# GpSimd computes the root of a row's norm ahead of the rope of the row before it

**Trace summary.** The page is one execution under the profiler, slowest core; times in us unless marked ns, Lnnn a source line. Parts: engine busy times, 40 slices in busy tenths (PEclk is TensorE's granted clock), DMA queues, the critical chain, the costliest instruction groups (busy, mean ns, idle before and its releaser), DMA issues.

```text
span 1688.7 us, 31471 instructions
## 1 busy us (share of the span) xinstructions
PE 1603.4 (95%) x13068; PEld 1534.2 (91%) x13068; DVE 1081.2 (64%) x1067; ACT 761.1 (45%) x995; POOL 470.2 (28%) x413
## 2 busy tenths in 40 slices
PE   5989998799999999999899999999999997999997
PEld 5989997699999999999789999976999996699997
DVE  7698769866555665564566555635655665476555
ACT  5424350154434543447554343655444355654432
POOL 6999627610000100016530000564100023510000
PEclk9999996799999999999999999989999997999999
DMA  6535540055555555554435555450555552045552
GB/s 220 211 124 199 199 151 1 1 175 175 178 198 189 172 199 199 180 192 149 152 102 178 199 188 196 140 184 1 175 197 179 196 174 76 25 168 199 181 198 75
DMA packets 39012, 265.74 MB, mean 157 GB/s; under 512 B 4352, under 2 KB 6400, under 8 KB 7328
## 3 DMA queue, kind: packets, MB, share of 16 engines
q1 hardware_dynamic: 37808, 261.41, 45.0%
q0 software_dynamic: 1136, 3.38, 0.8%
HBM read 263.70 MB, written 1.06 MB: 157 GB/s over the span
## 4 chain that ended last, share of the span: by engine, by line
PE 78%; DVE 10%; POOL 7%; issue 2%; ACT 2%; DMA 0%; DVEq 0%; SPq 0%; POOLq 0%; ACTq 0%
PE ps L539 72%; POOL tsq L284 2%; PE ps L829 2%; PE ps L819 2%; DVE gst L1455 2%; DVE wlo L1275 2%; DVE xlo L1281 1%; PE ps L807 1%; POOL trr L377 1%; DVE h L1291 1%; DVE tk L1505 1%; PE ps L714 1%; POOL tsq L285 1%; DMA h<-in_xT 0%; POOL pm L403 0%
## 5 line engine op out<-in xcount | busy, mean ns | idle before, releaser
L1275 DVE TENSOR_TENSOR wlo<-raw,whi 128x2048 fp32r<-128x2048 f32 x246 | 596.3, 2429 | 247.4 <-ACT whi L969 247.0
L539 PE MATMUL ps<-xhi,whi 128*128 128x256 f32 x2048 | 574.5, 280 | 26.2 <-DVE wlo L1275 13.4
L969 ACT CAST whi<-raw 128x2048 fp32r<-128x2048 f32 x246 | 469.4, 1912 | 252.7 <-PE ps L539 252.7
L539 PE MATMUL ps<-xlo,whi 128*128 128x256 f32 x2048 | 571.3, 279 | 0.0
L539 PE MATMUL ps<-xhi,wlo 128*128 128x256 f32 x2048 | 570.8, 279 | 0.0
L539 PEld LDWEIGHTS ps<-xhi,whi 128*128 128x128 f32 x2048 | 389.2, 190 | 30.7 <-DVE wlo L1275 14.4
L539 PEld LDWEIGHTS ps<-xhi,wlo 128*128 128x128 f32 x2048 | 389.5, 190 | 0.0
L539 PEld LDWEIGHTS ps<-xlo,whi 128*128 128x128 f32 x2048 | 388.7, 190 | 0.1
L539 PE MATMUL ps<-hhi,whi 128*128 128x256 f32 x1216 | 341.8, 281 | 0.2
L539 PE MATMUL ps<-hhi,wlo 128*128 128x256 f32 x1216 | 341.6, 281 | 0.0
L539 PE MATMUL ps<-hlo,whi 128*128 128x256 f32 x1216 | 341.3, 281 | 0.0
(11 more groups left out here) (235 smaller groups left out, 2074.1 us busy)
## 6 DMA issues: line engine op xcount, KB each, us to landing
raw<-in_wstream SPq DMA_DIRECT2D x247, 1024.0 KB, 4.9
h<-in_xT SPq DMA_DIRECT2D x1, 1024.0 KB, 8.3
out_hT<-h SPq DMA_DIRECT2D x2, 512.0 KB, 3.0
biasA<-bias_rows POOLq DMA_DIRECT2D x5, 192.0 KB, 5.2
biasB<-bias_rows POOLq DMA_DIRECT2D x3, 192.0 KB, 5.4
braw<-in_s5b POOLq DMA_DIRECT2D x1, 512.0 KB, 3.9
CL<-in_s5c POOLq DMA_DIRECT2D x4, 128.0 KB, 5.0
tg<-in_tgain POOLq DMA_DIRECT2D x1, 384.0 KB, 3.5
```

The costliest lines, as they stand in the source:

```text
L539: return pe.matmul(o, l, r, start=first, stop=last, skip_group_check=True)
L969: act.copy(whi[:, slot, :], raw[:, slot, :]).then_inc(S("whi_ready"), 1)
L1275: dve.tensor_tensor(wlo[:, slot, :], raw[:, slot, :], whi[:, slot, :], ALU.subtract)\
```

**Starting point.**

- median of 3 runs: 1692.23 us (1691.09 to 1692.69)
- profiled execution, its own time: 1690.46 us
- its span: 1688.7 us
- TensorE matmul busy: 1603.4 us, 95%
- VectorE busy: 1081.2 us, 64%
- ScalarE busy: 761.1 us, 45%
- GpSimd busy: 470.2 us, 28%
- chain that ended last: PE 78%, DVE 10%, POOL 7%

**Task.**

```python
qkv = (h @ w_qkv).reshape(bsz, seq, 3, N_HEADS, HEAD_DIM)
q = rms_norm(qkv[:, :, 0], q_gain).astype(f32)
k = rms_norm(qkv[:, :, 1], k_gain).astype(f32)
...
def rms_norm(x, g):
    xf = x.astype(jnp.float32)
    y = xf * lax.rsqrt(jnp.mean(xf * xf, axis=-1, keepdims=True) + EPS)
    return (y * g.astype(jnp.float32)).astype(x.dtype)

def partial_rope(x, cos, sin):          # ROT_DIM = 32 of 128
    half = ROT_DIM // 2
    x1 = x[..., :half]
    x2 = x[..., half:ROT_DIM]
    ...
    return jnp.concatenate([x1 * c - x2 * s, x2 * c + x1 * s, x[..., ROT_DIM:]], axis=-1)
```

**Modification.**

`token_rows` on GpSimd is split into `roots(c)` and `turn_pairs(c)`, and the loop calls `roots` for the next row before `turn_pairs` of this one, where both rows have a norm. The operations and the semaphores are the same.

```diff
-            def token_rows(st, _):
-
-                for c in TOK[st]:
-                    if not c["dst"]:
-                        continue
+            def token_rows(st):
+
+                rows = [c for c in TOK[st] if c["dst"]]
+
+                def roots(c):
                     b = c["n_dst"] % NROW
-                    if c["norm"]:
-                        hn, w, _g = c["norm"]
-                        pool.wait_ge(S(st + "_sq"), c["n_norm"] + 1)
-                        ms = tred[b][:, :, 0:hn]
-                        chain(pool.tensor_scalar(ms, ms, 1.0 / w, EPS, ALU.mult, ALU.add))
-                        pool.tensor_tensor(trr[b][:, :, 0:hn], ms,
-                                           power[:, 0:1].unsqueeze(2).to_broadcast([P, TT, hn]), ALU.pow)\
-                            .then_inc(S(st + "_root"), 1)
+                    hn, w, _g = c["norm"]
+                    pool.wait_ge(S(st + "_sq"), c["n_norm"] + 1)
+                    ms = tred[b][:, :, 0:hn]
+                    chain(pool.tensor_scalar(ms, ms, 1.0 / w, EPS, ALU.mult, ALU.add))
+                    pool.tensor_tensor(trr[b][:, :, 0:hn], ms,
+                                       power[:, 0:1].unsqueeze(2).to_broadcast([P, TT, hn]), ALU.pow)\
+                        .then_inc(S(st + "_root"), 1)
+
+                def turn_pairs(c):
+                    b = c["n_dst"] % NROW
+                    c0, hn, w, table, half = c["rope"]
+                    pool.wait_ge(S(st + "_normed"), normed_upto(st, c))
+                    cos, sin = rope(table, half)
+                    x = tk[b][:, :, c0:c0 + hn * w].rearrange("p t (h d) -> p t h d", h=hn)
+                    rope_steps(pool, chain, x, tsq[b][:, :, :].rearrange("p t c -> p (t c)"), cos, sin, half)
...
+                    pool.nop().then_inc(S(st + "_roped"), 1)
+
+                for n, c in enumerate(rows):
+                    follows_norm = n > 0 and rows[n - 1]["norm"]
+                    if c["norm"] and not follows_norm:
+                        roots(c)
+                    if n + 1 < len(rows) and c["norm"] and rows[n + 1]["norm"]:
+                        roots(rows[n + 1])
                     if c["rope"]:
...
+                        turn_pairs(c)
```

More of the change, by code:

```diff
@@ L364, in norm_scale @@
                         .then_inc(S("rtok_ready"), 1)
-            def token_rows(st, _):
-                for c in TOK[st]:
-                    if not c["dst"]:
-                        continue
+            def token_rows(st):
+                rows = [c for c in TOK[st] if c["dst"]]
+                def roots(c):
                     b = c["n_dst"] % NROW
-                    if c["norm"]:
-                        hn, w, _g = c["norm"]
-                        pool.wait_ge(S(st + "_sq"), c["n_norm"] + 1)
-                        ms = tred[b][:, :, 0:hn]
-                        chain(pool.tensor_scalar(ms, ms, 1.0 / w, EPS, ALU.mult, ALU.add))
-                        pool.tensor_tensor(trr[b][:, :, 0:hn], ms,
-                                           power[:, 0:1].unsqueeze(2).to_broadcast([P, TT, hn]), ALU.pow)\
-                            .then_inc(S(st + "_root"), 1)
-                    if c["rope"]:
[L381 to L395, removed]
@@ new lines, in roots @@
+                    hn, w, _g = c["norm"]
[12 more added lines that the diff above has]
+                    rope_steps(pool, chain, x, tsq[b][:, :, :].rearrange("p t c -> p (t c)"), cos, sin, half)
+                    if c["dup"]:
+                        for t in range(TT):
+                            chain(pool.tensor_copy(
+                                tsq[b][:, t, :].rearrange("p (v e d) -> p v e d", v=2, e=2),
+                                tk[b][:, t, 0:128].rearrange("p (v d) -> p v d", v=2).unsqueeze(2)
+                                .to_broadcast([P, 2, 2, 64])))
+                    if c["dst"][0] == "ckv":
+                        chain(pool.memset(krp[:, :, 0:64], 0.0))
+                        chain(pool.tensor_copy(krp[:, :, 64:96], tk[b][:, :, 128:160]))
+                    pool.nop().then_inc(S(st + "_roped"), 1)
@@ L506, in _ @@
             norm_scale(4)
-            token_rows("moba", pool)
+            token_rows("moba")
             for b in range(2):
@@ L519, in _ @@
             pool.dma_start(scratch, bvec[:, :]).then_inc(S("bvec_stored"), 16)
-            token_rows("ab", pool)
+            token_rows("ab")
             pool.wait_ge(S("bvec_stored"), 16)
@@ L528, in _ @@
             norm_scale(8)
-            token_rows("mla", pool)
+            token_rows("mla")
             pool.wait_ge(S("mla_kr"), 1)
```

**Outcome.** The edit hardly moved the run time (-0.25%).

| | before | after |
|---|---|---|
| median | 1691.12 us (14 runs, 1689.63 to 1692.69) | 1687.55 us (14 runs, 1683.12 to 1689.77) |
| ratio of the times | | 0.9975, 95% interval 0.9967 to 0.9984 |
| span of the profiled execution | 1688.7 us | 1686.2 us |

The change made the kernel faster by 0.25% (0.16 to 0.33%), that is by 4.2 us by the ratio (2.7 to 5.6 us) and by 3.6 us between the medians.

A forecast was written before the change was run, and what follows sets the result against it. The prediction took TensorE to set the pace of nearly the whole kernel. From 1692.2 us it subtracted 3.3 us of split waits and added 1.8 us for late ropes, giving 1690.7 us, range 1688.8 to 1693.2.

The forecast's parts named there:

- Where the change acts, and how the gain reaches the end: First attention stage only (eight rows): earlier roots, some 3 us, let VectorE scale and split weights sooner for TensorE.
- The gain was taken as 3.3 us: First attention stage: TensorE idles 3.3 us in all for VectorE's weight splits; earlier roots could remove all of it.
- The 1.8 us taken back for late ropes: First attention stage: ropes wait for the next row's squares, the last transposes may wait for them, costing 1.8 us.
- The mechanism on the slower side: Near the stage's end, back-to-back splits hold the seventh row's rope, TensorE waits for its transposes; time 1693.5 us.

**Why the prediction was wrong.**

The prediction was 1690.7 us, 1.5 us under the time before as it was then known (1692.23), with a range from 1688.8 us; measured were 1687.55 us against 1691.12 us, outside the range. Of the 3.15 us between forecast and measurement, 1.1 us are the time before, which fourteen runs put lower than three had done; the rest is the change itself.

**Where the change acts, and how the gain reaches the end: right.** It named the first attention stage alone, and said that an early root lets VectorE scale the row sooner and split sooner the weights that TensorE waits for. The traces show it: TensorE waited 3.3 us for splits there before the change and not at all after it. Outside this stage the profiles show no gain: the span without the stretch from this stage's last sum of squares to the next stage's was 1373.6 and 1377.6 us in two profiles of the kernel before, 1377.0 and 1378.9 us in two of the changed one.

**The gain was taken as 3.3 us; it is 5.0 us.** The projection took 73.7 and 73.8 us before and 68.7 us in both profiles after. The 3.3 us were the waits for splits as the profile sums them. That leaves out the wait of 0.4 us for the last rope, and that a restart costs more than the idle time in front of it: TensorE's busy time was 1.4 us longer for the same matmuls. The distance between two rounds tells it better. Counted from the last sum of squares, TensorE began the seventh chunk 0.6 us later than after the change (791.22 - 758.29 = 32.9 against 792.32 - 759.98 = 32.3 us); in each of the next four rounds it fell back 0.97 us (7.07 against 6.10 us), 3.9 us in all; and the wait for the last rope cost another 0.6 us.

**The 1.8 us taken back for late ropes were wrong: this is the step that failed.** Two things were argued. VectorE's scaling of the next row, falling on the first rope operation, would hold it up by its whole 1.1 us, so that GpSimd's round would shrink by only 0.2 us from 7.06 us. And each rope would come later, as it now waits for the squares of the next row, so that the last transposes might wait for their ropes. The size of 1.8 us was worked out from no row. Measured, the rope operations beside the scaling kept their 0.32 to 0.34 us, the scaling stretched from 1.14 to 1.62 us, and the round shrank by 1.13 us to 5.93 us, under the 6.10 us that TensorE needs for a row. The wait for the next row's squares came once, at the first rope (2.63 us of idle time, the first row below), which began 3.2 us later in the stage than before. With the shorter round GpSimd made that up, and the last rope began 6.1 us earlier (812.84 - 759.98 = 52.9 us against 817.22 - 758.29 = 58.9 us). No transpose waited; the last rope ended at 817.28 us, over 5 us ahead of its transposes at 822.43 us in the trace after.

```profile
770.71 0.89 POOL L375 TENSOR_SCALAR tred<-tred 128x4 f32<-128x4 f32 x1 [2.63 <-ACT tsq L1116]
...
813.65 2.43 POOL L286 TENSOR_TENSOR tk<-tk,par 128x64 f32<-128x64 f32 x1
816.16 0.32 POOL L287 TENSOR_TENSOR tk<-tk,par 128x64 f32<-128x64 f32 x1
816.56 0.32 POOL L288 TENSOR_TENSOR tk<-tk,tsq 128x64 f32<-128x64 f32 x1
816.96 0.32 POOL L289 TENSOR_TENSOR tk<-tk,tsq 128x64 f32<-128x64 f32 x1
```

```profile
822.43 0.60 PE L775 MATMUL ps<-par,tk 128*128 128x128 f32 x4
```

Only the long split held GpSimd up, once a round: 2.28 us of VectorE made a 0.32 us operation last 2.45 us. The Trainium skill says under "Who interferes with whom" (SBUF — State Buffer) that a VectorE instruction with two SBUF inputs contends with a GpSimd instruction that reads SBUF, that the port pair they share is an exclusive lock, and that issue order decides who blocks. The splits agree with that: the rope operation that began at 797.96 us, behind the split's 797.95 us, was held to the split's end. The scaling agrees only in part: the first rope operation began ahead of it (796.34 against 796.41 us) and was not held, but neither were the next three, and it was VectorE that lost 0.48 us. Why short instructions side by side went that way is not shown; it isn't a general rule that GpSimd gets in between VectorE's instructions, as the operations that sat through two splits show (4.51 and 4.81 us).

**The mechanism on the slower side was real, but the change stays clear of it.** The prediction feared that two splits back to back would hold a rope of the seventh row and that TensorE would wait for its transposes. With a second power of 1.02 us behind each root that is what happened: the round was 7.06 us, TensorE waited 5.5 us for ropes, one rope operation of the seventh row lasted 4.81 us, and the kernel was slower than before, at a ratio of 1.0021 (1.0007 to 1.0034). In these runs GpSimd's round of 5.93 us, under TensorE's 6.10 us, gained, and one of 7.06 us, over it, lost, both with the root ahead.

**The main cause of the measured outcome** is, then, that in the first attention stage GpSimd's round of root and rope went from 7.06 to 5.93 us, and so from over to under TensorE's 6.10 us a row; TensorE's waits in that stage's projection went, 5.0 us of them with their restarts. The measured 2.7 to 5.6 us hold it. That the early root is not enough by itself is shown by the kernel with the second power: with the round at 7.06 us TensorE waited for ropes in place of splits, and its projection took 75.4 us. A shorter round without the early root was not tried.

A part of the 5.0 us, 0.5 to 1.3 us, was lost again behind the projection in both profiles of the change, together with a spell at the lower granted clock (238.6 and 238.4 us to the next stage's last sum of squares, against 237.3 us before with the full clock and 237.9 us before with a spell). With the root ahead only from the fifth row on, the clock was full there and the stretch took 237.5 us, so the earlier end of the projection by itself costs nothing behind it. What stays open is whether the change makes the spell more likely, which two profiles of each kernel can't tell.

**What to carry to other kernels.**

A helper engine's order matters when its round is longer than the pace of the bound engine: compare the two rounds, start to start, and size the gain by their difference times the rounds that wait, and not by the waits that the profile sums alone. The first rounds may be nearly free where buffers are in hand: with the root ahead in only the last four of the seven places where the order can be changed, the projection still gained 4.45 of 5.08 us. When work moves beside that of another engine, ask what length of instruction it will meet there: four short VectorE instructions (1.14 us together when alone) held GpSimd up by nothing here, one of 2.28 us stopped it for its length. And when a change is worth less than single executions scatter by, compare the window of its stage in the traces: one execution of the kernel before, at 1686.97 us, was as fast as the changed kernel's median, with a higher mean clock and the projection as slow as ever.

**What the runs showed of the hardware.**

- Four VectorE instructions with two SBUF inputs (128x128) took 1.14 us alone or beside the power and 1.62 us beside a row of rope operations on GpSimd (128x64), which took 0.32 to 0.34 us as they did alone. In this pairing VectorE paid; why is not shown.
- A GpSimd operation caught by back-to-back splits may sit through two: 4.51 us before, 4.81 us in the kernel with the second power. A single split of 2.28 us made it last 2.30 us before, 2.45 us after the change and 2.62 us with the second power, against 0.32 us alone.
- Executions of one kernel differ in the granted clock and in time with it: of 25 executions of the kernel before, the five fastest, 1686.5 to 1687.6 us, had a mean of 0.970 to 0.973, the others, from 1689.9 us on, 0.964 to 0.969.
- The same stage repeats closely between executions (68.74 and 68.74 us, 73.82 and 73.68 us), while the rest of the span moved by up to 4.0 us; a stage's window told more of this change than any single time.
